# The gate chunks of a two-layer hybrid trunk: Silu on ScalarE straight out of PSUM, in place of a tanh on ScalarE and a product on VectorE

### What does this kernel compute?

```python
h = rms_norm(x, pre_w)
proj = h @ w_in
za, zb, zc, zd, gate = jnp.split(proj, SPLITS, axis=-1)
ya = rwkv7_mixer(token_shift(za, mu), ...)      # delta-rule state, chunks of 64
yb = swa_sink_attention(zb, sinks)              # window 128, softmax with a sink
yc = pool_mixer(zc, pool_w, pool_scale)
yd = spatial_gating(zd, sgu_norm_w, sgu_w, sgu_b)
y = jnp.concatenate([ya, yb, yc, yd], axis=-1) * jax.nn.silu(gate)
return x + rms_norm(y @ w_out, post_w)
```

### Which lines change?

Every gate chunk is read from PSUM once, by one Silu of ScalarE that writes its place in `yT` and frees the bank. The tanh into a float32 ring buffer, which the token-shift chunks share, and the VectorE product from that buffer and the bank are gone. Those who read a gate wait for ScalarE's count of chunks instead of VectorE's. The factors of a half that stood against the missing half of the tanh form are taken out of the constants.

```diff
-    cb[:, slice(*CB["bh"])] = same * 0.5
+    cb[:, slice(*CB["bh"])] = same
...
-        cf[:, b] = 2.0 if b >= first else 0.0
+        cf[:, b] = 1.0 if b >= first else 0.0
...
-    if is_shift(_u, _g, _c) or _g in GATES:
+    if is_shift(_u, _g, _c):
         RING[_u, _g, _c] = len(RINGC)
...
     def act_ck(q, e, it):
...
-        if is_shift(u, g, c) or g in GATES:
+        if is_shift(u, g, c):
             pr = ring_prev(u, g, c)
...
         elif g in GATES:
-            e.activation(out=ringbuf(u, g, c)[:, 0:512], in_=P[:, :], func=AF.Tanh, scale=0.5).then_inc(*a_ck.hit(key))
+            e.activation(out=yT[:, GATES[g] + c, :], in_=P[:, :], func=AF.Silu).then_inc(*a_ck.hit(key, free))
...
     def dve_ck(q, e, it):
...
-        elif g in GATES:
-            q.wait_ge(a_ck, key)
-            e.scalar_tensor_tensor(out=yT[:, GATES[g] + c, :], in0=ringbuf(u, g, c)[:, 0:512], scalar=1.0, in1=P[:, :], op0=ALU.add, op1=ALU.mult)\
-                .then_inc(*v_ck.hit(key, free))
...
     def dve_gn(q, e, it):
...
-            q.wait_ge(v_ck, (u, "GA", p))
+            q.wait_ge(a_ck, (u, "GA", p))
```

More of the change, by code:

```diff
@@ L926, in dve_prog @@
         for l in range(L):
-            for off, n, m_, a_ in ((OMU, 13, -1.0, 1.0), (W0, 8, 0.5, 0.0), (NKK, 4, -32768.0, 0.0), (KA, 4, 0.5, 0.0), (KB, 4, -0.5, 1.0),
-                                   (LNW, 12, 0.5, 0.0)):
+            for off, n, m_, a_ in ((OMU, 13, -1.0, 1.0), (W0, 8, 0.5, 0.0), (NKK, 4, -32768.0, 0.0), (KA, 4, 0.5, 0.0), (KB, 4, -0.5, 1.0)):
                 e.tensor_scalar(out=pc(l, off, n), in0=pc(l, off, n), scalar1=m_, scalar2=a_, op0=ALU.mult, op1=ALU.add).then_inc(*v_set.hit((l, off)))
         q.wait_ge(a_set, "es")
-        e.tensor_scalar(out=es[:, :], in0=es[:, :], scalar1=2.0, scalar2=None, op0=ALU.mult).then_inc(*v_set.hit("es2"))
+        e.tensor_scalar(out=pc(0, SNW, 4), in0=pc(0, SNW, 4), scalar1=1.0, scalar2=None, op0=ALU.mult).then_inc(*v_set.hit("es2"))
         q.wait_ge(d_small, "all")
@@ L1110, in dve_ao @@
         q.wait_ge(p_att, ("t", u, i))
-        q.wait_ge(v_ck, (u, "GB", 3))
+        q.wait_ge(a_ck, (u, "GB", 3))
         e.tensor_tensor(out=yT[:, 4:8, sl], in0=tiles(common(it)[:, :].bitcast(BF16)[:, 0:512], 4), in1=yT[:, 4:8, sl], op=ALU.mult)\
@@ L1133, in dve_pm @@
         q.wait_ge(p_pl, (u, g))
-        q.wait_ge(v_ck, (u, "GC", g))
+        q.wait_ge(a_ck, (u, "GC", g))
         e.scalar_tensor_tensor(out=yT[:, 8 + g, :], in0=common(it)[:, :], scalar=pc(UNITS[u][0], PSC + g), in1=yT[:, 8 + g, :], op0=ALU.mult, op1=ALU.mult)\
@@ L1164, in dve_sg @@
         q.wait_ge(g_sg, ("u", u, g))
-        e.scalar_tensor_tensor(out=yT[:, 12 + g, :], in0=stmp[:, :], scalar=0.5, in1=yT[:, 12 + g, :], op0=ALU.mult, op1=ALU.mult).then_inc(*v_sg.hit(("y", u, g)))
+        e.scalar_tensor_tensor(out=yT[:, 12 + g, :], in0=stmp[:, :], scalar=1.0, in1=yT[:, 12 + g, :], op0=ALU.mult, op1=ALU.mult).then_inc(*v_sg.hit(("y", u, g)))
     def dve_fo(q, e, it):
@@ L1337, in pool_sg @@
         q.wait_ge(a_ck, (u, "U", g))
-        q.wait_ge(v_ck, (u, "GD", g))
+        q.wait_ge(a_ck, (u, "GD", g))
         e.tensor_tensor(out=yT[:, 12 + g, :], in0=yT[:, 12 + g, :], in1=ug[:, g % 2, :], op=ALU.mult).then_inc(*g_sg.hit(("u", u, g)))
```

### What did one profiled run look like?

How to read it: one execution, slowest core, us unless ns; L and a number is a source line. 1 busy time by engine, 2 the same in 40 slices (tenths; PEclk the granted TensorE clock), 3 DMA queues, 4 the chain that set the end, 5 groups by cost and what they waited for, 6 DMA issues and landing times.

```text
span 2595.6 us, 55627 instructions; the slowest of 8 cores (2558.5 to 2595.6 us)
## 1 busy us (share of the span) xinstructions
PE 1946.2 (75%) x21868; PEld 986.0 (38%) x22208; DVE 1178.0 (45%) x1934; ACT 974.3 (38%) x1639; POOL 415.5 (16%) x686
## 2 busy tenths in 40 slices
PE   3788676586877885676768767857987997888892
PEld 2344332243333442333434334524443453344341
DVE  1444534344353543253434446555445564554432
ACT  3434434222354331254512434355234455422420
POOL 1212022000222100211200112121011212200210
PEclk9899888798999998898989988877998998999996
DMA  8895678768547566635567743233335322335243
GB/s 195 188 193 110 127 143 160 132 185 198 166 120 168 160 149 171 169 111 195 132 144 168 202 144 119 88 117 115 119 144 170 144 107 74 119 135 188 102 162 114
DMA packets 45327, 379.32 MB, mean 146 GB/s; under 512 B 5136, under 2 KB 5392, under 8 KB 22160
## 3 DMA queue, kind: packets, MB, share of 16 engines
q1 hardware_dynamic: 39024, 298.42, 33.7%
q0 software_dynamic: 6048, 77.34, 20.1%
HBM read 413.75 MB, written 91.23 MB: 195 GB/s over the span
## 4 chain that ended last, share of the span: by engine, by line
PE 43%; DMA 19%; issue 12%; ACT 12%; DVE 11%; POOL 2%; DVEq 0%; SPq 0%; ACTq 0%; POOLq 0%
PE dense L554 19%; PE dense L549 11%; PE solve L574 6%; DMA sb_xr<-x 5%; DMA sb_pw<-post_norm_w 4%; DMA sb_wbuf<-wsc_in 3%; DMA sb_xt<-x 2%; PE comm L574 2%; DMA sb_xr<-x_scratch 2%; DVE sb_xr L1180 1%; ACT sb_xn L760 1%; DMA sb_xt<-x_scratch 1%; DMA sb_wbuf<-w_in_p 1%; DVE sb_PR L1032 1%; PE dense L551 1%
## 5 line engine op out<-in xcount | busy, mean ns | idle before, releaser
L554 PE MATMUL dense<-sb_hT,sb_wbuf 128*128 128x512 bf16 (+1 forms) x4246 | 1055.6, 396 | 126.0 <-issue 25.9
L554 PEld LDWEIGHTS dense<-sb_hT,sb_wbuf 128*128 128x128 bf16 x4464 | 421.4, 103 | 604.5 <-issue 225.2
L549 PE MATMUL dense<-sb_wbuf,sb_yT 128*128 128x512 bf16 x1447 | 361.8, 397 | 48.6 <-ACT sb_aob L837 20.4
L549 PEld LDWEIGHTS dense<-sb_wbuf,sb_yT 128*128 128x128 bf16 x1536 | 143.9, 101 | 205.8 <-issue 66.0
L1043 DVE TENSOR_TENSOR sb_TT<-solve,sb_TT 128x512 bf16<-128x512 f32 x160 | 109.9, 687 | 168.5 <-PE solve L574 168.4
L837 ACT ACTIVATE sb_aob<-dense 128x512 bf16<-128x512 f32 x96 | 57.3, 597 | 323.6 <-DVE sb_hT L994 323.6
L1032 DVE TENSOR_TENSOR sb_PR<-solve,sb_cb 128x512 bf16<-128x512 f32 x256 | 163.3, 680 | 26.3 <-PE solve L574 25.8
L994 DVE TENSOR_TENSOR sb_hT<-dense,sb_pw 128x512 bf16<-128x512 f32 x96 | 66.3, 690 | 221.4 <-PE dense L549 161.5
L1291 POOL TENSOR_TENSOR sb_Hf<-sb_hs,sb_sC 128x256 f32<-128x256 f32 x64 | 43.1, 674 | 663.1 <-DVE sb_hs L1057 663.0
L881 ACT CAST sb_PR<-solve 128x512 bf16<-128x512 f32 x128 | 74.9, 585 | 160.3 <-PE solve L574 160.1
L984 DVE SCALAR_TENSOR_TENSOR sb_rk<-dense,sb_pcol,sb_shb 128x512 f32<-128x512 f32 x56 | 42.0, 750 | 201.4 <-ACT sb_shb L806 192.9
(11 more groups left out here) (175 smaller groups left out, 2966.1 us busy)
## 6 DMA issues: line engine op xcount, KB each, us to landing
sb_wbuf<-wsc_in SPq DMA_DIRECT2D x41, 2048.0 KB, 8.9
sb_wbuf<-wsc_in SPq DMA_DIRECT2D x35, 1536.0 KB, 8.0
sb_wbuf<-wsc_out SPq DMA_DIRECT2D x24, 2048.0 KB, 9.2
wsc_in<-w_in_p POOLq DMA_DIRECT2D x13, 2048.0 KB, 25.3
sb_wbuf<-w_in_p POOLq DMA_DIRECT2D x8, 2048.0 KB, 18.1
wsc_out<-w_out_p POOLq DMA_DIRECT2D x8, 2048.0 KB, 22.5
sb_xr<-x SPq DMA_DIRECT2D x32, 512.0 KB, 7.8
x_scratch<-sb_xr SPq DMA_DIRECT2D x32, 512.0 KB, 3.8
```

Source lines behind the costliest of these rows:

```text
L549: mm = e.matmul(P[:, :], lhsT=yT[:, k, c * 128:(c + 1) * 128], rhs=wt[:, k, :], start=s_, stop=t_)
L554: mm = e.matmul(P[:, 0:m], lhsT=wt[:, k, c * 128:(c + 1) * 128], rhs=hh[:, k, 512 - m:512], start=s_, stop=t_)
```

### What were the times without the change?

| | |
|---|---|
| time, median of 2 runs | 2644.53 us (2608.66 to 2680.4) |
| time of the profiled execution | 2597.45 us |
| span of its slowest core (all: 2558.5 to 2595.6) | 2595.6 us |
| TensorE matmul busy | 1946.2 us (75%) |
| VectorE busy | 1178.0 us (45%), 1934 instructions |
| ScalarE busy | 974.3 us (38%), 1639 instructions |
| GpSimd busy | 415.5 us (16%) |
| chain that ended last, by engine | PE 43%, DMA 19%, issue 12%, ACT 12%, DVE 11%, POOL 2% |
| granted TensorE clock | 0.903 on the slowest core |

### Did it help?

New time over old: 0.986, so faster.

The changed kernel takes 2561.42 us (median of 11 runs, 2545.75 to 2656.95), the kernel before beside it 2606.38 us (median of 10). The ratio is 0.986, with a 95% interval of 0.9808 to 0.9911: about 37 us faster. Measured again later on another chip, as one of the experiments, the ratio was 0.9909 (0.9864 to 0.9954). The 2644.53 us given ahead of the prediction were the median of two runs, one of them 2680.4 us, a disturbed run of a kind that the ratios leave out.

What follows compares the result with a forecast made beforehand. TensorE was taken to bound most of the kernel, waiting at gates also for ScalarE, VectorE and residual loads. A gain of 25 us less 16 us of table loads gave about 10 us faster: 2634 us, range 2590 to 2675.

Steps and rivals of the forecast that it cites:

- the 65.8 us of work: VectorE's busy time in the 96 gate products of 686 ns, which the change was to remove.
- TensorE's direct wait for the products: At the gates, TensorE waited directly for VectorE's products only 16.4 us, the first part of the expected gain.
- as much again: Shorter hand-overs to VectorE's other work, in group norm and solve, may match the 16.4 us; gain 16 to 35 us.
- 25 in the sum: The gain from removing the products as entered in the final sum, 25 us, before 16 us for table loads.
- The table loads: On ScalarE, 33 to 45 more loads of 1.28 us, 42 to 58 us, about a third or 16 us on the path.
- 2 to 4 more in each of the six full units around attention and group norm: Additional ScalarE table loads per full unit, if Silu lies in a set without Exp.
- About 3 more in each of some seven preparation pieces: Additional ScalarE table loads in each preparation piece that runs among gates, part of the 33 to 45.
- the residual steps: The last residual steps on VectorE, claimed to stay in its order and keep their waits for the residual's loads.

### Why was the prediction wrong?

It said 2634 us, a gain of 10 us (0.4%); the gain was 37 us (1.4%), and the time of 2561.42 us lies below its range of 2590 to 2675. The main cause that the runs show is that VectorE no longer stops at every gate chunk until ScalarE has done it: with that stop alone put back into the changed kernel, as a wait without an instruction, the time was 2588.35 us, 1.0021 of the kernel before (0.9973 to 1.0069), where the change had reached 0.986.

Times of stretches below are sums over the six full units, from the last output-projection chunk ahead of the gates to the last U chunk, mean of 8 cores: 1237.7 us before, 1204.7 us after (mean of two executions), 33.0 us less.

- That the change removes 96 VectorE products of 686 ns and keeps 96 ScalarE passes of 596 ns: right, and the Silu took 596 ns. But the 65.8 us of work did not count as such: with as much idle work at the same places and no wait, the ratio was 0.9875 (0.9799 to 0.9951).
- That TensorE's direct wait for the products, 16.4 us, with "as much again" for hand-overs to other work, bounds the gain at 16 to 35 us (twice 16.4 is 33), 25 in the sum: this is the step that failed. A kernel with tanh in Silu's place, which has the table loads of the kernel before, passed the stretches 48.8 us sooner than that, so the term was worth about twice its 25 us. The step priced the product by the engine that waits for the bank. The larger price stood in a row that the prediction read only as a duration: ahead of the products VectorE idled 147.7 us for ScalarE's tanh. What stands behind the product in VectorE's order waits as long, whether it needs the gate or not. In unit 4 a product of the preparation began 3.3 us after its input was ready, and 0.1 us after the change; seven of the 32 preparation pieces were late in this way, by 25.7 us together, 4.0 us after the change and 22.7 us with the stop put back. TensorE's idle time tells the same (mean of 8 cores): its direct wait for the bank fell from 20.3 to between 10.8 and 12.2 us, its other waits for VectorE from 172.4 to between 146.4 and 153.0 us.
- The table loads, 33 to 45 more, a third of them or 16 us on the path: the 16 us came out, at 11 to 16 us, but by luck, as two errors cancelled. There are 21 more (26.9 us), and 40 to 60% of their time counted. "2 to 4 more in each of the six full units around attention and group norm" holds: all 21 net, 3.5 per unit. "About 3 more in each of some seven preparation pieces" does not: there are none more. A piece in unit 4 had one load ahead of ln and one ahead of the gate's tanh, and now has one ahead of exp and one ahead of Silu. After the exps the ln needs none, and neither does the next piece's tanh after Silu.
- That the residual steps stay in VectorE's order and keep their waits for the loads of x: right. VectorE's idle time for these loads even rose, from 69.1 to 106.9 us on the slowest core of each profiled execution, presumably as it reaches them sooner.

The sum by the runs, over the stretches: the stop is worth 17 to 24 us. The first is with the stop alone put back, on four cores only, as the granted clock of the others was low (0.890 to 0.897); the second is with the stop and VectorE freeing the bank by a short copy, at a ratio of 0.9987 (0.994 to 1.0035). The loads cost 11 to 16 us. Of the 48.8 us that leaves 24 to 32 us that no run isolated, as much as the stop itself or more by this measure, though in the time of the whole kernel the stop took back all of the gain. Some 13 us of it show directly in units 1, 2 and 4 between the output projection and C: 136.4, 143.7 and 129.5 us before, 131.0, 139.3 and 125.9 us with the stop and the bank freed by VectorE. In units 1 and 2 the cores of one execution differ by about as much, and there is only one profiled execution of the kernel before, so a part may be scatter. It is only argued that the rest are the products themselves: the 686 ns are spent just when VectorE comes out of its stop and others wait, while free-running work fills idle time. The seven late pieces bear this out in part, as they were 3.0 us later in all before than with the stop alone. That the bank was held longer than in either run may add to it. The split between the stop and what came right behind it stays open.

The 2644.53 us from which the prediction counted were also high, 38 us over the median of ten runs; that moved the time, though not the ratio, and the ratio was missed as well.

On the loads, the Trainium skill, "ScalarE: Activation LUTs", section "Table sets: the hidden batching unit", lists one set with exp and tanh and another with exp and ln. The trace agrees: in the kernel before, exp follows tanh without a load, a load stands ahead of ln, and after it exp runs without one. "ScalarE activation tables: per-element evaluation and per-set limits" of the Trainium skill, section "Table sets in the compiler and the runtime", says that the loads are placed greedily, for the longest run. That fits what moved here: the 8 loads that the preparation's ln lost are the 8 that its exp gained, as if with Silu between the pieces the compiler took the set with ln already at the exp.

### What carries over to other kernels?

When a PSUM bank is emptied by two engines in turn, look at the idle time of the second engine ahead of its instruction and at what stands behind it in that engine's order, and not only at who waits for the bank: a bare wait there took back the whole 1.4% here, 65.5 us of unblocked work nothing. What is won by taking an operation out of an engine's order is best looked for where its input comes late. Before a function is swapped, count the table loads that move, piece by piece: here 21 came, 8 others only changed places, and about half of the time of the 21 was on the path.

### What did the runs show of the hardware?

- Silu needed a table load when it followed exp (unit 4 of the kernel after, at 1414.48 us), and so did Gelu after Silu (unit 1, at 725.74 us), while tanh after Silu needed none (unit 4, the preparation's tanh at 1421.07 us after the Silus at 1415.77). Each load took 1283 ns.
- A Silu from PSUM to bf16 in SBUF took 596 ns for 128x512, the tanh to float32 596 ns.
- A bn_stats over 128x512 bf16 with 6 values of output took 683 ns, as much as the product with two float32 inputs and 512 outputs (686 ns).
